# A later place for two output blocks, longer PSUM bank lists for two others, and an earlier weight load in a two-layer convolution trunk

## What was changed

In group B, for steps b = 2 and 3 of heads 3 and 7 the call of `mid` moves from ahead of the third projection (gc) and its ScalarE copy to behind them; the step b = 4 keeps its place. The banks of gc and hb are then taken from the ring one at a time, gc's ahead of the output block and hb's behind it. In group A, head 4, the bank lists of the output blocks in steps b = 1 and b = 4 become lists of eight: the bank that stood fourth (3 at b = 1, 0 at b = 4) is first used by the seventh group, and the six groups ahead of it take the other three in turn. At the end of A head 7, one weight load is issued ahead of the first `a_samp`, and one instead of two between the two.

```diff
@@ -647,8 +647,10 @@
         pipe(3, b)
         if b == NB - 1:
             w_free(3)
+            if st["j"] == 7:
+                w_load(1)
             a_samp(st["j"], 0)
-            w_load(2)
+            w_load(1 if st["j"] == 7 else 2)
             a_samp(st["j"], 1)
             if st["j"] + 1 < 8:
                 a_hist_load(st["l"], st["j"] + 1)
@@ -733,14 +735,18 @@
             pipe(2, b)
         if b_pend and b_pend[0][2] % 2:
             b_flush()
-        if mid is not None:
+        if mid is not None and last:
             mid()
         if g is None:
-            bgc, bhb = [pool_all.next() for _ in range(2)]
+            bgc = pool_all.next()
         proj(s_gc, b, bgc)
         igc = rot_th.next()
         P.op("act", (lambda e: e.activation(out=th_t[:, igc, 0:n], in_=bank(bgc, n), func=AF.Copy)),
              reads=[bank_r[bgc]], writes=[th_r[igc]])
+        if mid is not None and not last:
+            mid()
+        if g is None:
+            bhb = pool_all.next()
         proj(s_hb, b, bhb)
         if g is not None:
             pipe(3, b)
@@ -857,7 +863,7 @@
                 st_y(s)
 
     b0_rot = ((2, 3, 6, 7, 0, 1), (0, 1, 4, 5, 6, 7, 2, 3), (0, 1, 4, 5, 2, 3), (2, 3, 4, 5, 0, 1), (0, 1, 4, 5, 6, 7, 2, 3))
-    out_rot = ((0, 2, 3, 1), (1, 0, 2, 3), (3, 1, 0, 2), (0, 3, 2, 1), (2, 3, 1, 0))
+    out_rot = ((0, 2, 3, 1), (1, 0, 2, 1, 0, 2, 3, 2), (3, 1, 0, 2), (0, 3, 2, 1), (2, 3, 1, 2, 3, 1, 0, 3))
     for l in range(DEPTH):
         for j in range(8):
             if l == 0 and j == 0:
```

## The program it belongs to

```python
h = rmsnorm(x, norm_g)
p = jnp.einsum('btd,de->bte', h, w_in)                  # 1024 -> 7168
a_val, a_gate, z_a, gb, gc, hb, z_b = jnp.split(p, splits, axis=-1)
# group A
u = a_val * jax.nn.sigmoid(a_gate)
ca, new_a = causal_dwconv(u, buf_a, conv_a_w)           # width 31
ca = head_layernorm(ca + conv_a_b, ln_a_g, ln_a_b)
y_a = jax.nn.silu(ca) * jax.nn.silu(z_a)
# group B
v = gc * hb
cb, new_b = causal_dwconv(v, buf_b, conv_b_w)           # width 3
y_b = gb * cb * jax.nn.silu(z_b)
y = jnp.einsum('bte,ed->btd', jnp.concatenate([y_a, y_b], axis=-1), w_out)
x = x + y
```

## The kernel as it stood

| What | Value |
|---|---|
| median of 3 runs | 1281.69 us (1278.83 to 1282.39) |
| the profiled execution, its own time | 1278.88 us |
| its span, slowest core (core 1) | 1277.3 us |
| PE busy | 1185.3 us (93%) |
| DVE busy | 773.1 us (61%) |
| ACT busy | 508.0 us (40%) |
| POOL busy | 239.4 us (19%) |
| granted TensorE clock, mean, core 1 | 0.989 |
| share of PE in the chain that ended last | 70% |

### Profiler output for the unedited kernel

One profiled execution on the slowest core, in us unless ns is written; L12 is line 12 of the kernel. 1 busy time (PEld: TensorE's weight loads), 2 busy tenths in 40 slices (PEclk: granted clock), 3 DMA queues, 4 the chain that ended last, 5 costly groups with the idle time before them and its releaser, 6 DMA issues.

```text
span 1277.3 us, 23058 instructions; the slowest of 8 cores (1268.6 to 1277.3 us)
## 1 busy us (share of the span) xinstructions
PE 1185.3 (93%) x7706; PEld 630.0 (49%) x7706; DVE 773.1 (61%) x1470; ACT 508.0 (40%) x812; POOL 239.4 (19%) x341
## 2 busy tenths in 40 slices
PE   4899999999999999999889999999999999999983
PEld 1445554555555555554445545455555555555441
DVE  3655456455676665665954446655566666666595
ACT  4677643775411101112446764367632110111242
POOL 0144413333010000100003443324401000000000
PEclk9899999999999999999999999999999999999997
DMA  9877753684172224330437774347514221223028
GB/s 246 159 111 127 112 84 58 110 134 90 13 117 45 34 44 78 43 51 6 42 51 120 123 112 87 65 83 132 103 22 67 33 34 23 44 34 46 6 110 171
DMA packets 98756, 101.27 MB, mean 79 GB/s; under 512 B 34448, under 2 KB 79760, under 8 KB 98576
## 3 DMA queue, kind: packets, MB, share of 16 engines
q1 hardware_dynamic: 76800, 57.56, 23.7%
q0 software_dynamic: 20880, 37.89, 20.1%
q10 hardware_dynamic: 960, 4.34, 1.7%
HBM read 92.93 MB, written 13.37 MB: 83 GB/s over the span
## 4 chain that ended last, share of the span: by engine, by line
PE 70%; DMA 9%; DVE 6%; ACT 5%; SPq 4%; issue 4%; DVEq 0%; ACTq 0%; POOL 0%; POOLq 0%
PE ps L332 64%; DMA rep<-ubuf 7%; PE ps L447 4%; SPq L586 3%; ACT sq L351 2%; SPq L284 2%; PE ps L466 1%; DMA x_sb<-xT 1%; DVE ubuf L612 1%; DVE acc L701 1%; DVE x_sb L384 1%; PE ps L358 1%; DVE h_sb L376 1%; ACT L494 1%; DMA wsl<-w_out_r 1%
## 5 line engine op out<-in xcount | busy, mean ns | idle before, releaser
L332 PE MATMUL ps<-h_sb,wsl 128*128 128x424 bf16 (+1 forms) x4400 | 818.6, 342 | 0.0
L332 PEld LDWEIGHTS ps<-h_sb,wsl 128*128 128x128 bf16 x4400 | 426.0, 98 | 358.8 <-issue 13.1
L332 PE MATMUL ps<-y_sb,wsl 128*128 128x424 bf16 (+1 forms) x1280 | 239.1, 345 | 17.9 <-DVE y_sb L704 5.8
L398 DVE TENSOR_TENSOR x_sb<-x_sb,ps 128x424 f32<-128x424 f32 (+1 forms) x320 | 179.3, 589 | 41.3 <-PE ps L332 25.7
L332 PEld LDWEIGHTS ps<-y_sb,wsl 128*128 128x128 bf16 x1280 | 124.7, 98 | 128.0 <-issue 29.6
L314 POOL DMA_DIRECT2D wsl<-w_in_r x112 | 60.9, 547 | 536.6 <-PE ps L332 470.4
L742 ACT ACTIVATE th_t<-ps 128x424 f32<-128x424 f32 (+1 forms) x80 | 41.7, 522 | 236.4 <-PE ps L332 202.7
L723 ACT ACTIVATE sz_t<-ps 128x424 f32<-128x424 f32 (+1 forms) x80 | 41.8, 522 | 219.7 <-PE ps L332 202.5
L701 DVE SCALAR_TENSOR_TENSOR acc<-ubuf,cw_b_sb,acc 128x424 f32<-128x424 bf16 (+2 forms) x176 | 106.6, 606 | 18.4
L612 DVE SCALAR_TENSOR_TENSOR ubuf<-th_t,ps 128x424 bf16<-128x424 f32 (+1 forms) x80 | 46.1, 577 | 107.5 <-PE ps L332 82.5
L425 POOL TENSOR_TENSOR sq<-usam,hista 128x992 f32<-128x992 bf16 x32 | 59.7, 1867 | 220.8 <-DVE oa_t L612 220.7
(11 more groups left out here) (50 smaller groups left out, 714.0 us busy)
## 6 DMA issues: line engine op xcount, KB each, us to landing
wsl<-w_in_r POOLq DMA_DIRECT2D x112, 256.0 KB, 6.0
rep<-ubuf SPq DMA_DIRECT2D x256, 109.0 KB, 5.2
wsl<-w_out_r POOLq DMA_DIRECT2D x32, 256.0 KB, 5.7
x_sb<-xT SPq DMA_DIRECT2D x16, 424.0 KB, 13.7
y_fm<-x_sb SPq DMA_DIRECT2D x16, 424.0 KB, 2.7
rep<-ubuf SPq DMA_DIRECT2D x128, 47.0 KB, 2.3
hista<-hist_a SPq DMA_DIRECT2D x16, 255.5 KB, 5.0
oa_copy<-sa_orig ACTq DMA_DIRECT2D x2, 1664.0 KB, 15.6
```

The costliest lines, as they stand in the source:

```text
L332: ins = e.matmul(bank(bk, n), lhsT=l_, rhs=r_, start=(i == 0), stop=(i == len(pairs) - 1))
L398: P.op("dve", (lambda e, bk=bk, m=m: e.tensor_tensor(out=x_sb[:, m, c0:c0 + n], in0=x_sb[:, m, c0:c0 + n], in1=bank(bk, n), op=ALU.add)), ...
```

## On the chip

Run time stayed within half a per cent, down by 0.48%.

The changed kernel took 1274.47 us (median of 6 runs) against 1280.85 us for the kernel before on the same chip: a ratio of 0.9952, 95% interval 0.9939 to 0.9965, or 6.1 us faster (4.5 to 7.8). The forecast was 1275.5 us. One of the six runs of the changed kernel, 1385.61 us, had four cores at a lower granted clock, as some runs of the other kernels here had too; the medians in this document include such runs and the ratios leave them out, and without it the median is 1273.68 us.

The account below looks back on a forecast made before the run. The prediction took TensorE, busy 93% of the span, as the bound, so only gaps could change: 3.8 + 2.9 + 4.8 - 4.4 = 7.1 us gained, one expected lost to other waits, giving 1275.5 us, between 1270.5 and 1281.5.

Parts of the forecast that it names:

- the weight load: First w_out block of group B: its two waits for weights go with the load issued one sample sum earlier, 2.9 us gained.
- the bank lists: A head 4, b = 1 and 4: the fourth output group waits for the first add, not the silu; 3.8 us gained in both layers.
- a lump of one microsecond: Whole kernel: of the 7.1 us summed gain, one us was expected to be lost to other waits.
- its way to a slow end: Head 7's delay passes whole into both layer ends, some 4 us each; closed gaps return as group A copy waits: 1284 us.
- The output blocks behind gc: Group B: a gc projection of 1.43 us fills waits for VectorE's y; 4.8 us gained, the two waits at b = 4 staying.
- The squares in head 7: Head 7, b = 3: four squares behind gc's ScalarE copy leave TensorE only the statistics; 2.2 us lost per layer, 4.4 in both.

## Afterwards

### Why the prediction was right

The time came out 1.0 us below the forecast, inside the range, and the direction with it. The forecast was counted from 1281.69 us, the median of three runs, so its gain was 6.2 us; measured were 6.1 (4.5 to 7.8). The sum had four terms, each a gap of TensorE in one place, and every one of the mechanisms is there. Two sizes were off beyond their intervals, the weight load about 2.7 us too small and the bank lists about 2.4 us too large, and they made up for each other: the direction was earned, the close hit is partly luck.

**The main cause: the weight load.** With the early weight load alone the kernel took 0.9956 of the time before, 5.6 us less (4.1 to 7.3), nearly all of the 6.1 us of the whole change. Before, GpSimd stood idle for 9.9 us ahead of its sample sum, worked that off and only then, 5.9 us later, issued the load; now it issues the load 2.1 us ahead of the sum, and TensorE no longer waits for those weights. The forecast gave it 2.9 us, the sum of two waits on the slowest core. Over the eight cores the mean of that sum is 3.6 us, and it is zero after; the stretches around the two places shortened by 4.05 us. So the term was mis-sized by reading one core, and it happened to be the core with the smallest value (2.9, against up to 4.2 on others). What lies between 4.05 and 5.6 us is within the interval of the time (whose lower end is 4.1) and wasn't traced further.

**The bank lists.** The forecast: the fourth output group of two blocks in A head 4 waits for a silu (0.43 and 1.86 us), the longer lists let it wait for the first add, 0.4 us, in its place; 3.8 us in two layers. At b = 4 exactly this is seen: 0.32 us, released by the add. But with the lists alone the kernel was 1.4 us faster (0.4 us slower to 3.3 us faster). The stretch of head 4 gave 2.4 us of the 3.8, since the output block of b = 4 then waited 1.2 us longer, over both layers, for VectorE's y of group A. The stretch behind took 1.4 back, 0.9 of it seen as longer waits for the DMA of the group A copies and for the w_out weights. The forecast had a lump of one microsecond for such returns in all, and named these copies as its way to a slow end; the wait for y it didn't have. That step was too small: for this one term alone 2.6 us were lost.

**The output blocks behind gc.** The forecast: gc fills the wait of 1.45 us ahead of the block of b = 2 in B head 3 and its like, 4.8 us in all. The blocks start without a wait after, and the mean wait for y_sb fell from 5.9 to 2.0 us; the two waits at b = 4 stayed, as said. With the three harmless places of each layer moved alone the kernel was 5.9 us faster (4.0 to 7.7), so the 4.8 us hold.

**The squares in head 7.** The forecast: at b = 3 the squares for the statistics, moved with the block behind ScalarE's copy of gc, leave TensorE idle; 2.2 us a layer, 4.4 in both. Putting that one place back made the changed kernel 5.1 us faster by the ratios (about 3.2 to either side) and 3.4 by the medians, and 3.5 us (1.0 to 6.0) in the kernel that has the move alone: the size holds, within this noise. On cores whose clock stayed at 1.00 TensorE took 16.05 us from the output block of b = 2 to that of b = 3, and 14.51 before: 1.5 us more, where the forecast had 1.2. From the last output blocks of head 3 to those of head 7 such cores took 168.5 us in the first layer, and 166.1 to 166.4 with the place put back: 2.1 to 2.4 us, where the forecast had 2.2.

What the forecast didn't have is the clock. At this place the granted clock fell 11 times out of 16 (eight cores, two layers), in the kernel before and with the place put back never. On core 3 TensorE had been busy for 2.32 of 4.80 us before it fell from 1.00 to 0.50; the last pair of statistics took 0.86 us in place of 0.52 and the output block behind 7.17 in place of 5.90. These 1.6 us are as much as the waits themselves grew by there (1.55, from 0.96 to 2.51 us). By the medians the place cost about 2.5 us in the second layer and 1.5 in the first, where 1.8 us of a longer head 7 came back before the next layer's first output block; how was not traced. With the statistics alone put back and the block left in its new place the waits were those of before and the block took 5.90 us, so it is the squares and not the block that cost. On this clock the Trainium skill, on its page "TensorE: Matmul & The Clock Gate", section "What's actually happening", says that a gate passes a share of a 2.4 GHz clock by how busy the array has been lately, with the two levels 1.2 and 2.4 GHz. The trace agrees on the levels: the granted clock was 0.50 from 598.70 to 602.05 us and 1.00 behind that. It doesn't show what decides between them, since four other cores had the same waits at this place in the first layer and kept 1.00.

**The sum of the parts.** The three parts alone give ratios of 0.9989, 0.9956 and 0.9981, 9.4 us together, where the change gives 6.1. Each has an interval of about 1.7 us to either side, so that the difference of 3.3 us (about 3.4 to either side) is not clear of noise, and no mechanism for it was tested. It stays open.

The change left 3 to 5 us behind: with one of its four places undone the kernel takes 1270.25 us, 0.9912 of the time before.

### What to carry to other kernels

When work is moved past an instruction, everything in the same call moves with it, on every engine: here an output block took four ScalarE squares with it behind a copy that had to wait for TensorE, gained nothing at that place, and cost 3 to 5 us of what the three other places had gained. Issue a load ahead of an engine's long compute as soon as its slot is free, above all where that engine stands idle in front of the compute. And take a small wait from all cores before it goes into a sum, because the slowest core's list can hold the smallest value of it.

### What the runs showed of the hardware

Behind a row of short waits, the longest of them 1.67 us, the granted clock of TensorE fell to its lower level, 1.2 GHz. On core 3 of the changed kernel TensorE was busy for 2.32 of 4.80 us; then (us, then PE, PEld, DVE, ACT, POOL, then PEclk):

```profile
598.70:602.05 3.35, 3.21 (x10) 1.39 (x11) 0.59 (x1) 2.16 (x3) 0.00 (x0) 0.50 0.02 5
602.10:606.50 4.40, 4.40 (x26) 2.37 (x25) 3.66 (x7) 0.15 (x1) 0.00 (x0) 1.00 0.00 0
```

The kernel before had 3.20 us with 2.23 busy at the same place and kept 1.00. The waits and the busy time alone don't settle it, though. Core 4, in the same execution, had the same waits and kept its clock, and its output block took 5.89 us:

```profile
590.40 0.52 PE L358 MATMUL ps<-sq,ones_s 128*128 128x424 bf16 x2 [1.67 <-ACT sq L351]
...
593.15 5.89 PE L332 MATMUL ps<-y_sb,wsl 128*128 128x424 bf16 x32
```

The same is seen one block later, at b = 4 of head 7, where the waits are much the same on cores 1 and 5 of the kernel before. Core 5 there:

```profile
608.00:614.50 6.50, 4.23 (x21) 1.65 (x19) 5.87 (x11) 5.00 (x6) 1.05 (x2) 0.95 0.50 80
614.50:621.00 6.50, 6.50 (x31) 3.16 (x29) 4.47 (x9) 2.37 (x3) 0.00 (x0) 0.79 0.00 1
```

and core 1, at the same place:

```profile
609.00:615.60 6.60, 4.33 (x23) 1.79 (x21) 5.97 (x11) 4.99 (x6) 1.05 (x2) 1.00 0.49 74
615.60:622.00 6.40, 6.40 (x37) 3.52 (x36) 5.88 (x11) 2.36 (x3) 0.00 (x0) 1.00 0.03 6
```

Busy for 4.23 of 6.50 us the one lost its clock, and the next output block came 12.91 us after the last; busy for 4.33 of 6.60 us the other kept it, with 11.61 us. So a row of short waits can cost twice: once as idle time and once in the matmuls behind it. On the cores where the second came, the stretch through head 7 was longer by 0.7 to 1.7 us (169.26 to 170.24 against 168.53 to 168.55 us in the first layer of the changed kernel). What decides whether it comes on a core, no run here shows.

The bank wait of 1.86 us, from 202.79 us on, was mostly a change of ScalarE's tables, ahead of the silu that frees the bank. ScalarE, core 1 of the kernel before, then core 3 of the kernel after at the same step:

```profile
202.70 1.28 ACT L626 ACT_TABLE_LOAD   x1
...
201.77 1.28 ACT L626 ACT_TABLE_LOAD   x1
203.06 0.52 ACT L626 ACTIVATE sz_t<-ps 128x416 f32<-128x416 f32 x1
```

The Trainium skill, on its page "ScalarE: Activation LUTs", section "What ACT_TABLE_LOAD costs", gives about 1283 ns for the load and 1380 ns for a drain beside it. The 1.28 us agree; of the drain this trace shows nothing: the silu begins 10 ns after the load ends, and the activation ahead of the load ended 20 ns before it began.
